# A two-layer encoder on one core: the next layer's state-space step and angles computed in the late expert stage, TensorE's first products in another order, unread products at two norms

**Profile.** One profiled execution on the slowest core, in us unless ns is written; L12 is line 12 of the kernel. 1 busy time (PEld: TensorE's weight loads), 2 busy tenths in 40 slices (PEclk: granted clock), 3 DMA queues, 4 the chain that ended last, 5 costly groups with the idle time before them and its releaser, 6 DMA issues.

```text
span 2186.7 us, 38943 instructions
## 1 busy us (share of the span) xinstructions
PE 2044.9 (94%) x12654; PEld 1747.4 (80%) x12654; DVE 1489.2 (68%) x2950; ACT 1036.9 (47%) x1761; POOL 664.7 (30%) x548
## 2 busy tenths in 40 slices
PE   6998899977999999999989898998789999999997
PEld 4664799876888999999866548998778899999996
DVE  6883677776776666666688727777767766666665
ACT  3443345576335444444344424546853444444443
POOL 2993366664000000000049915666620000000000
PEclk9999999999999999999989999999999999999999
DMA  4222445301558555555323125542035565555553
GB/s 172 85 88 116 158 158 177 106 29 68 192 192 296 190 185 188 183 191 183 126 93 106 49 116 179 177 163 88 21 106 192 192 223 190 183 189 184 190 184 115
DMA packets 90107, 329.32 MB, mean 151 GB/s; under 512 B 10355, under 2 KB 14579, under 8 KB 87964
## 3 DMA queue, kind: packets, MB, share of 16 engines
q1 hardware_dynamic: 89996, 328.13, 43.9%
q10 hardware_dynamic: 16, 0.02, 0.0%
HBM read 324.94 MB, written 3.16 MB: 150 GB/s over the span
## 4 chain that ended last, share of the span: by engine, by line
PE 48%; issue 35%; POOL 13%; ACT 1%; DVE 1%; POOLq 1%; DMA 1%; ACTq 0%; SPq 0%; DVEq 0%
PE ps L731 23%; PE ps L752 16%; POOL arena L1600 7%; POOL v_raw L1600 4%; PE ps L762 3%; PE ps L703 3%; POOL u_raw L1600 2%; PE ps L694 1%; PE ps L814 1%; PE ps L596 1%; DMA arena<-in_keys 1%; PE ps L773 0%; DVE arena L1185 0%; ACT apart L1108 0%; POOLq L1622 0%
## 5 line engine op out<-in xcount | busy, mean ns | idle before, releaser
L752 PE MATMUL ps<-v_hl,w_hl 128*128 128x512 f32 x3072 | 733.4, 393 | 6.6 <-DVE v_hl L1185 6.5
L752 PEld LDWEIGHTS ps<-v_hl,w_hl 128*128 128x128 f32 x3072 | 569.0, 189 | 126.3 <-DVE v_hl L1185 9.9
L731 PEld LDWEIGHTS ps<-h_hl,u_hl 128*128 128x128 f32 x4800 | 598.2, 192 | 12.8
L731 PE MATMUL ps<-h_hl,u_hl 128*128 128x256 f32 x4800 | 607.9, 283 | 0.0
L1600 POOL TENSOR_TENSOR arena<-arena 128x256 f32<-128x256 f32 (+1 forms) x240 | 197.3, 865 | 638.5 <-DVE arena L1185 637.2
L1037 ACT ACTIVATE v_hl<-v_raw 128x1024 fp32r<-128x1024 f32 x208 | 220.9, 1062 | 306.4 <-PE ps L752 283.5
L1185 DVE TENSOR_TENSOR u_hl<-u_raw,u_hl 128x1024 fp32r<-128x1024 f32 x148 | 181.4, 1225 | 198.6 <-ACT u_hl L999 194.8
L999 ACT ACTIVATE u_hl<-u_raw 128x1024 fp32r<-128x1024 f32 x144 | 152.9, 1062 | 247.6 <-PE ps L731 243.1
L1185 DVE TENSOR_TENSOR v_hl<-v_raw,v_hl 128x1024 fp32r<-128x1024 f32 x208 | 253.9, 1221 | 13.3 <-ACT v_hl L1037 12.8
L731 PE MATMUL ps<-h_hl,v_hl 128*128 128x256 f32 x1344 | 171.5, 285 | 0.1
L731 PEld LDWEIGHTS ps<-h_hl,v_hl 128*128 128x128 f32 x1344 | 164.8, 192 | 1.7 <-issue 0.5
(11 more groups left out here) (170 smaller groups left out, 2404.6 us busy)
## 6 DMA issues: line engine op xcount, KB each, us to landing
u_raw<-in_expert_u SPq DMA_DIRECT2D x208, 512.0 KB, 3.3
v_raw<-in_expert_v SPq DMA_DIRECT2D x208, 512.0 KB, 3.3
v_raw<-in_expert_u SPq DMA_DIRECT2D x48, 512.0 KB, 4.4
u_raw<-in_expert_v SPq DMA_DIRECT2D x48, 512.0 KB, 3.3
arena<-in_w_in SPq DMA_DIRECT2D x16, 512.0 KB, 3.5
arena<-in_w_in SPq DMA_DIRECT2D x8, 1024.0 KB, 5.1
arena<-in_ssm_b SPq DMA_DIRECT2D x16, 512.0 KB, 4.4
arena<-in_w_out SPq DMA_DIRECT2D x2, 4096.0 KB, 12.2
```

Source lines behind the costliest of these rows:

```text
L731: m = pe.matmul(ps[:, bank, o:o + S], hl[:, wp, k, :], h_hl[:, hp_, k, :], start=(k == 0 and j == 0), stop=(k == DC - 1 and j == 2))
L752: m = pe.matmul(ps[:, 2 * a + half, :], w_hl[s][:, wp, a * P:(a + 1) * P], v_hl[s][:, vp, half * 512:(half + 1) * 512], start=(first and j ...
```

**Starting point.**

| | before |
|---|---|
| time, median of 3 runs (lowest to highest) | 2189.05 us (2186.85 to 2193.67) |
| the profiled execution: its time, its span | 2188.51 us, 2186.7 us |
| TensorE busy (matmul, weight load) | 2044.9 us (94%), 1747.4 us (80%) |
| VectorE busy | 1489.2 us (68%) |
| ScalarE busy | 1036.9 us (47%) |
| GpSimd busy | 664.7 us (30%) |
| chain that ended last, by engine | PE 48%, issue 35%, POOL 13%, ACT 1%, DVE 1% |

**Computes.**

```python
for l in range(DEPTH):                       # DEPTH = 2
    proj = rmsnorm(x, norm_mix[l]) @ w_in[l] # q, k, v (512 wide each) and u (512 wide)
    attn = dilated_attention_mixture(q, k, v, rel_bias)
    # state-space part, forward and backward in time:
    step = exp(log_step); lam_bar = exp(lam * step)
    b_bar = ((lam_bar - 1.0) / lam) * b
    states = scan(a * s + b_bar @ u, a = lam_bar)
    y = gelu(d_skip * u + real(c @ states), both directions)
    ab = y @ w_glu[l]; ssm = ab[:half] * sigmoid(ab[half:])
    x = x + concat(rmsnorm(attn), rmsnorm(ssm)) @ w_out[l]
    # product-key experts: 16384 rows u and v, gates from the top 16 of 8 heads
    h = rmsnorm(x, norm_ffn[l])
    x = x + (gates * gelu(h @ expert_u[l].T)) @ expert_v[l]
return rmsnorm(x, norm_final)
```

**Change tried.** The parameters and constants are loaded first of all. step_sizes and step_powers (ScalarE) and step_angles and fine_angles (VectorE) run once ahead of the first layer, and then in the first eight late chunks of each layer for the layer that follows (after the last layer once more, with the last layer's parameters). For that angle, par and sm move in the arena to where the gates have been read early. At the beginning of a layer the first two turn_ins stand ahead of the third table and of the coefficients, TensorE's first B products ahead of the q projection and the second ahead of the k projection, and ScalarE makes table 0 before it copies u and table 1 before it copies q and k. keep_busy puts products on TensorE that nobody reads: 10 where a layer begins, 6 in the second norm.

```diff
+        angle = take(NQ * NT * 32)...   # these three now lie right behind xs
+        par = take(3 * 32)...
+        sm = take(24 * 32)...
+        PAR_READ = -(-at[0] // S)
...
         def _(sp):
+            sp.dma_start(par, ssm_par[0:1, :, :, :]...).then_inc(s_par, 16)
+            sp.dma_start(cst[:, :], consts).then_inc(s_const, 16)
             for a in range(TT):
                 sp.dma_start(xs[:, a, :], x[a * P:(a + 1) * P, :]).then_inc(s_xin, 16)
-            sp.dma_start(cst[:, :], consts).then_inc(s_const, 16)
...
+                sp.wait_ge(s_wt, l * PK + PAR_READ)
+                load_par(l + 1 if more else l)
...
+            def keep_busy(n, bank):
+                for _ in range(n):
+                    pe.matmul(ps[:, bank, 0:S], ident, cst[:, 0:S], start=True, stop=True)
             with pe.Fori(0, DEPTH) as l:
                 pe.wait_ge(s_toep_sb, 1)
+                keep_busy(10, 7)
                 for a in range(TT):
                     pe.wait_ge(s_xn, 4 * l + a + 1)
                     transposes(xn, a, s_tr)
...
                 project(0, 3, 0, DC)
+                b_pair(0, 0)
                 project(0, 0, 0, DC)
-                b_pair(0, 0)
+                b_pair(0, 1)
                 project(0, 1, 0, DC)
                 project(0, 2, 0, TT)
-                b_pair(0, 1)
...
                 transposes(xn, 0, s_tr)
                 w_out_half(1, 1)
+                keep_busy(6, 3)
                 pe.wait_ge(s_xn, 4 * l + 4)
                 transposes(xn, 1, s_tr)
...
+            def step_sizes(l):
+                act.wait_ge(s_par, 16 * (l + 1))
+                act.activation(sm[:, 0, :], par[:, 2, :], ACT.Exp).then_inc(s_p1, 1)
+            def step_powers(l):
+                act.wait_ge(s_p2, l + 1)
+                act.activation(sm[:, 3, :], sm[:, 2, :], ACT.Exp)
+                act.activation(sm[:, 9, :], sm[:, 7, :], ACT.Sin, scale=TWO_PI_BELOW)
+                act.activation(sm[:, 8, :], sm[:, 7, :], ACT.Abs)
+                act.drain()
+                act.activation(sm[:, 10, :], sm[:, 8, :], ACT.Sin, ...).then_inc(s_p3, 1)
+            act.wait_ge(s_memset, 1)
+            step_sizes(0)
+            step_powers(0)
...
-                (the same instructions, at this place in every layer)
+                table_of(ACT.Sin)
...
+                angles(0)
                 copy_u(0)
+                angles(1)
                 copy_qk(0)
-                angles(0)
-                angles(1)
                 copy_v(0)
...
+                for j in range(8):
+                    late(0, j, True)
+                    if j == 0:
+                        act.wait_ge(s_wt, l * PK + PAR_READ)
+                        step_sizes(l + 1)
+                    if j == 3:
+                        step_powers(l + 1)
...
-                (VectorE: step, phase and angle chain, at this place in every layer)
-                for g in range(FIRST_PAIRS):
-                    block_turns(g)
+                block_turns(0)
+                block_turns(1)
                 dve.wait_ge(s_p3, l + 1)
                 dve.tensor_copy(ps[:, MAG_BANK, 0:n_all], mag)
+                turn_in(0, 0)
+                turn_in(0, 1)
+                block_turns(2)
                 (coefficients, as before)
-                turn_in(0, 0)
-                turn_in(0, 1)
...
+                for j in range(8):
+                    late(0, j)
+                    if j == 1:
+                        step_angles(l + 1)
+                    if j in (2, 3, 4, 5):
+                        fine_angles(j - 2)
+                with dve.Fori(0, (PK - EARLY) // 8 - 2) as i:
                     for j in range(8):
-                        c = i * 8 + j + EARLY
-                        weights(c, j % 2)
-                        low_v(c, j % 2, v_raw[j % 2])
-                        low_u(c + AHEAD, j % 2)
+                        late(i + 1, j)
```

More of the change, by code:

```diff
@@ L127, in encoder @@
         xs = xs_f.rearrange("p (a n) -> p a n", a=TT)
+        angle = take(NQ * NT * 32).rearrange("p (n j) -> p n j", j=32)
+        par = take(3 * 32).rearrange("p (k n) -> p k n", k=3)
+        sm = take(24 * 32).rearrange("p (k n) -> p k n", k=24)
+        PAR_READ = -(-at[0] // S)
         w_slot_f = take(DC * 512)
@@ L135, in encoder @@
         v_sb = take(TT * P).rearrange("p (a n) -> p a n", a=TT)
-        attn = take(TT * AW).rearrange("p (a n) -> p a n", a=TT)
+        attn_f = take(TT * AW)
+        attn = attn_f.rearrange("p (a n) -> p a n", a=TT)
+        angle_t = attn_f.rearrange("p (n j) -> p n j", j=32)
+        BIAS_AT = -(-at[0] // S)
         bias_f = take(NH * 3 * P)
@@ L160, in encoder @@
         c_tmp = take(4 * NT * 32).rearrange("p (j n m) -> p j n m", j=4, n=NT)
-        angle_t = probs_f.rearrange("p (n j) -> p n j", j=32)
         pT = take(2 * S).rearrange("p (s a t) -> p s a t", s=2, a=TT)
@@ L164, in encoder @@
         ysum = take(2 * S).rearrange("p (s t) -> p s t", s=2)
-        angle = take(NQ * NT * 32).rearrange("p (n j) -> p n j", j=32)
-        par = take(3 * 32).rearrange("p (k n) -> p k n", k=3)
-        sm = take(24 * 32).rearrange("p (k n) -> p k n", k=24)
         stat = take(32)
@@ L331, in _ @@
         def _(sp):
+            sp.dma_start(par, ssm_par[0:1, :, :, :].rearrange("o p k n -> (o p) k n")).then_inc(s_par, 16)
+            sp.dma_start(cst[:, :], consts).then_inc(s_const, 16)
             for a in range(TT):
                 sp.dma_start(xs[:, a, :], x[a * P:(a + 1) * P, :]).then_inc(s_xin, 16)
-            sp.dma_start(cst[:, :], consts).then_inc(s_const, 16)
             sp.wait_ge(s_relones, 1)
@@ L378, in first_load, with load_par @@
                     sp.dma_start(bias, overlap).then_inc(s_bias, 16)
+            def load_par(l):
+                sp.dma_start(par, ssm_par[bass.ds(l, 1), :, :, :].rearrange("o p k n -> (o p) k n"))\
+                    .then_inc(s_par, 16)
             def layer(l, more):
                 sp.wait_ge(s_layer, 1 + l)
-                sp.dma_start(par, ssm_par[bass.ds(l, 1), :, :, :].rearrange("o p k n -> (o p) k n"))\
-                    .then_inc(s_par, 16)
                 with sp.Fori(0, NQ - 1) as q:
@@ L489, in layer @@
                     if j == 0:
-                        sp.wait_ge(s_wt, l * PK + FIRST_READ)
+                        sp.wait_ge(s_wt, l * PK + BIAS_AT)
                         sp.dma_start(xs_f, x_d.ap()).then_inc(s_xback, 16)
                     elif more and j < 5:
+                        if j == 4:
+                            sp.wait_ge(s_wt, l * PK + FIRST_READ)
                         first_load(l + 1, j - 1)
@@ L856, in table_of @@
                 act.activation(fence[0:1, 0:1], fence[0:1, 1:2], func)
+            def step_sizes(l):
[7 more added lines that the diff above has]
+                act.drain()
+                act.activation(sm[:, 10, :], sm[:, 8, :], ACT.Sin, scale=-TWO_PI_BELOW, bias=half_pi_c)\
+                    .then_inc(s_p3, 1)
+            act.wait_ge(s_memset, 1)
+            step_sizes(0)
+            step_powers(0)
             act.wait_ge(s_toep_mm, 1)
@@ L861, in _ @@
             act.dma_start(toep_d.ap(), toep_sb).then_inc(s_toep_d, 16)
-            act.wait_ge(s_memset, 1)
             def squares(src, n, j, scratch):
@@ L1145, in _ @@
                 last = (PK - EARLY) // 8 - 1
-                with act.Fori(0, last) as i:
+                for j in range(8):
[5 more added lines that the diff above has]
+                        step_powers(l + 1)
+                with act.Fori(0, last - 1) as i:
                     for j in range(8):
-                        late(i, j, True)
+                        late(i + 1, j, True)
                 for j in range(8):
@@ L1185, in tt, with wide, step_angles @@
                 return dve.tensor_tensor(o, a, b, op)
+            lr, li, step = par[:, 0, :], par[:, 1, :], sm[:, 0, :]
+            theta, sig, mag, turns, whole, phi = (sm[:, i, :] for i in (1, 2, 3, 4, 5, 7))
+            n_all = NQ * NT
+            def wide(i):
+                return sm[:, i, :].unsqueeze(2).broadcast_to([P, n_all, 32])
+            ab = over(steps_ab, n_all)
+            def step_angles(l):
+                dve.wait_ge(s_p1, l + 1)
+                tt(theta, li, step, ALU.mult)
+                tt(sig, lr, step, ALU.mult)
+                dve.drain()
+                dve.tensor_scalar(turns, theta, INV_TWO_PI, None, ALU.mult)
+                dve.drain()
+                dve.tensor_scalar(whole, turns, ROUND, ROUND, ALU.add, ALU.subtract)
+                dve.drain()
+                dve.scalar_tensor_tensor(theta, whole, -TWO_PI_A, theta, ALU.mult, ALU.add)
+                dve.drain()
+                dve.scalar_tensor_tensor(theta, whole, -TWO_PI_B, theta, ALU.mult, ALU.add)
+                dve.drain()
+                dve.tensor_scalar(sm[:, 6, :], theta, INV_TWO_PI, None, ALU.mult)
+                dve.drain()
```

(39 more changed lines are left out.)

**Predicted.** At a layer's beginning the chain of waits ends on GpSimd's first drive sum, then a coupled VectorE, GpSimd and TensorE loop. 2189 - 16.5 - 2.4 + 2 = about 2172; forecast 2171 us, range 2160 to 2181.

**After the run.** New time over old: 0.989, so faster.

| | before | after |
|---|---|---|
| time, median (lowest to highest) | 2189.16 us (2186.85 to 2193.67), 4 runs | 2165.85 us (2165.23 to 2167.40), 4 runs |
| ratio, 95% interval | | 0.989 (0.9876 to 0.9904) |
| profiled span | 2186.7 us | 2165.6 us |
| TensorE busy, mean granted clock | 2044.9 us, 0.981 | 2047.3 us, 0.987 |
| VectorE, ScalarE busy | 1489.2, 1036.9 us | 1518.9, 1028.9 us |

What follows compares the result with a forecast made beforehand.

Steps and rivals of the forecast that it cites:

- The change takes the 8.8 us chain out of that path: Layer beginning: VectorE's step, phase and angle chain leaves the path to the first turn_in; 15 to 18 us over two layers.
- a lead of 7.5 to 9 us a layer: First scan: 7.5 us earlier, or 9 if the u projection runs in 3.7 instead of 5.74 us.
- the first turn_in 11 us earlier: Layer beginning: u projection, ScalarE's copy and first B products end at about 1109.2 instead of 1120.1 us.
- 2 us of stalls: Late expert chunks: the moved VectorE chain and ScalarE table loads give back 1 us a layer, 2 in all.
- The unread products: They keep the clock up: u projection 3.7 instead of 5.74 us, and 2.4 us from the query products.
- the query products: Second norm: first query product 6.03 us, warm 3.6; half the saving counted, 1.2 us a layer, 2.4 in all.
- The strongest way to a slower kernel: Late chunks' products held back 5 us a layer, stage's loop swallows the lead; about 2195 us; slower: 0.03.

**Why the prediction came out right in the total, and where its steps missed.**

The forecast was 2171 us with a range of 2160 to 2181; measured were 2165.85 us against 2189.16, a gain of 23.3 where 18 were forecast.

The main cause: at each layer's beginning two paths led to the third turn_in, one over VectorE's step and angle chain of 8.8 us, the other over the k projection, ScalarE's copy of q and k with the first tables queued behind it, and the second B products behind the v projection. The change cuts both. With the unread products in all four kernels, neither cut gives 2184.69 us, the moved chain alone 2182.21 (2.5 off), the new order alone 2181.80 (2.9 off), and both 2165.85 (18.8 off). If the two added up it would be 5.4; the other 13.4 us come only with both. In the second layer's traces the third turn_in comes 22.8 us behind hT before the change and 23.2 with the unread products alone, 20.1 with the chain moved and the old order kept, 21.4 with the new order and the chain in its place, and 14.8 with both. The profiles name the bound each time. With the chain moved and the old order kept, VectorE stood 6.17 us for a table whose angles had been ready for over 11 us; with the new order and the chain in its place, VectorE worked from hT to the third turn_in without such a wait, and TensorE stood 3.60 us for it. With everything as changed and only the second B products behind the k and v projections, the kernel took 2178.06 us: 12.2 of the gain hang on their place. The traces do not carry the whole of the 13.4: at the first scans of the two layers together the part that comes only with both is 6.8 us. The remainder arises later, in part where stretches at half rate fall, and no run here separates it.

Point by point:

- "The change takes the 8.8 us chain out of that path": as a reason this step missed. The chain was one of two nearly equal bounds. I read VectorE's busy row and did not follow ScalarE's queue, whose copy of q waited 8.59 us for the k projection ahead of the first table. I then named the right bound of the kernel after (projection, copy, first B products, then the coefficients), so that the size came out: I had counted a lead of 7.5 to 9 us a layer at the first scan, and the traces show 8.0 us in the first layer and 8.7 in the second (17.4 less the 8.7 with which the layer began), at the first scan as at the third turn_in. I also placed the first turn_in 11 us earlier and it was 12.2 in the second layer, measured from the start of the u projection (18.7 before, 6.5 after).
- Chain and order together, less 2 us of stalls, were to bring about 13 us without any help of the clock (7.5 us a layer); with all unread products taken out the kernel took 2175.06 us, 13.4 off. That these agree so closely is in part luck: the lead at the first scan was then 7.0 and 6.4 us instead of 7.5, and the 2 us of stalls did not come.
- The unread products were the term mis-sized. I counted 1.5 us for two u projections and 2.4 for two query products, 3.9 in all, and they measured 9.2 (2175.06 against 2165.85 us). Of the 8.1 us between the two profiled executions, 1.0 had arisen at the first scan of the first layer, and 2.3 more arose from the second layer's beginning to its first scan, where the transposes fell from 3.67 to 1.91 us and the u projection from 5.71 to 3.69; 2.0 came with the second layer's query product, 5.70 against 3.72. In the first layer the ten outlasted the norm, so that the transposes began at 17.20 us instead of 15.46. The remaining 2.8 us are the balance of places where stretches at half rate fell differently. The largest is the last group of output products of each state-space stage, which took 3.63 us in both layers without the unread products and 1.92 with them, and made 4.1 us of difference up to the gated unit; about 1.3 went the other way. As the kernel before has either length too, I don't ascribe them to the unread products.
- For the query products the forecast was 2.4 us, half of what a warm one would save. In the changed kernel they fell from 6.03 to 5.41 us in the first layer and from 5.59 to 3.72 in the second, 2.5 in all. That the sum fits is luck: the first stayed mostly at half rate. The granted clock that I gave for the first one before the change, 0.65, is 0.61 in its window.
- I left out what the idle gap does to the stage behind it. Before, TensorE was granted 0.86 of its clock in the 25 us from the first turn_in on, after it 1.00 in the 25 us from the third. With the old order put back, the same projection cost 5.88 us there instead of 3.72. But little of this reached the time: from the first scan to the 17th the lead grew by 0.6 us in each layer, from 8.0 to 8.6 and from 8.7 to 9.3.
- The 2 us of stalls in the late stage did not come. The first layer's lead was 8.1 us at its first down product and 8.7 at its last sum, with the chain and five table loads in between, and TensorE was busy 45.00 of 45.00 us where they ran. Over both layers ScalarE's table loads even fell, from 68 to 61, as writing out the first eight chunks freed the loop behind them from one Gelu load in each turn.
- The strongest way to a slower kernel, stalls of 5 us a layer and the lead swallowed by the stage's loop, did not come either: the lead of 8.0 us at the third turn_in was 8.7 at that stage's end.

On the two levels of the clock the page "TensorE: Matmul & The Clock Gate" of the Trainium skill, section "What's actually happening", gives 1.2 GHz after idling and 2.4 GHz when busy. The traces agree with the two levels: the second layer's transposes cost 3.67 us without and 1.91 us with unread products in the gap ahead of them, and a part at half rate explains lengths of the query product between 3.7 us and twice that.

**What to carry to other kernels.**

Before pricing the removal of a chain, follow every other in-order queue that feeds the same consumer, and move it too: two bounds that lie within 3 us of each other make each cut alone look worthless (2.5 and 2.9 us here), where both together were worth 18.8. In a software pipeline look at what lets the second stage's first work start, not only the first: four products, 1.1 us together, that started 18.2 instead of 10.1 us behind hT cost 12.2 us. Products at half rate behind an idle gap of TensorE cost time where the next engine waits for them (2.3 us at the second layer's beginning), and little where it does not (0.6 us a layer in the first scans). Work for an engine that is not busy can move for free into a stage that another engine fills.

**What the runs showed of the hardware that was not expected.**

The first layer lost 1.3 us of its lead between the routing scores and the selection (9.3 to 8.0 us), although nothing there was changed. VectorE's chain of the routing heads lost 5.8 us between the fourth and the seventh cast (8.65 to 2.89). The timeline of the kernel after, GpSimd's differences beside VectorE's cast and products:

```profile
284.94 4.72 POOL L1664 TENSOR_TENSOR u_hl<-u_raw,u_hl 128x1024 fp32r<-128x1024 f32 x2 [0.44 <-ACT u_hl L1038]
285.11 2.29 DVE L1509 CAST arena<-arena 128x64 f32<-128x64 uint32 x1
287.32 2.89 DVE L1220 TENSOR_TENSOR arena<-arena 128x512 f32<-128x512 f32 x1
...
295.11 0.20 DVE L1523 CAST arena<-arena 128x64 f32<-128x64 uint32 x1
```

The same cast of 64 columns, which took 0.20 us in the kernel before, took 2.29 us when it started just behind a GpSimd operation of 2.4 us, and ended with it, and the element-wise product behind it took 2.89 us instead of 0.69. The page "SBUF — State Buffer" of the Trainium skill, section "Who interferes with whom", says that a cast can enter a mode that uses the port pair shared with GpSimd, that a tensor_tensor with both inputs in SBUF contends with GpSimd's reads, and that whoever issues first has the pair for the whole instruction while the other blocks. The trace agrees, and shows that a shift of nine microseconds in when the two meet can hand back some of a gain; that it was this and no other cause of the 1.3 us I did not test.

The stretch from the last scan of a layer to its first gated-unit product took 12.8 to 13.2 us in seven of the sixteen layers of the eight traces, and 14.9 to 15.1 us in the other nine. What tells them apart is the last group of output products (c @ states) ahead of the gated unit: it took 1.92 us in each of the seven and 3.40 to 3.63 in each of the nine. Both occur in the kernel before, here in its first layer (L596) and then in its second:

```profile
181.04 1.92 PE L596 MATMUL ps<-u_raw,c_more 128*32 128x256 f32 x16
184.60 1.98 PE L694 MATMUL ps<-arena 128*128 128x512 f32 x4 [1.64 <-ACT arena L949]
```

```profile
1262.26 3.63 PE L596 MATMUL ps<-u_raw,c_more 128*32 128x256 f32 x16
...
1267.54 2.84 PE L694 MATMUL ps<-arena 128*128 128x512 f32 x6 [1.65 <-ACT arena L949]
```

So two traces can differ by 2.1 us a layer according to whether a stretch at half rate falls on these products, whatever the change is for. With the unread products alone on the kernel before, 2.3 of the 2.6 us between the profiled spans arise here, in the second layer.
